# Scores of the new samples as rows, softmax on 104 partitions, and a new order of ScalarE's and DVE's work in the r, k, v blocks

**Trace summary.** The page is one execution under the profiler, slowest core; times in us unless marked ns, Lnnn a source line. Parts: engine busy times, 40 slices in busy tenths (PEclk is TensorE's granted clock), DMA queues, the critical chain, the costliest instruction groups (busy, mean ns, idle before and its releaser), DMA issues.

```text
span 2391.7 us, 57924 instructions
## 1 busy us (share of the span) xinstructions
PE 2356.3 (99%) x23350; PEld 2324.5 (97%) x23350; DVE 1460.2 (61%) x1996; ACT 985.5 (41%) x1270; POOL 83.1 (3%) x137
## 2 busy tenths in 40 slices
PE   7999999999999999999999999999999999999999
PEld 7999999999999999888899999999999999999999
DVE  6555455555557586666766786766555555545554
ACT  5333334333334543445322345544343333333333
POOL 0000000000003100000000000020000000000000
PEclk9999999999999999899999999999999999999999
DMA  6666566555555844333423635755555555555555
GB/s 235 202 225 210 181 224 238 176 185 183 177 168 185 274 156 166 116 115 124 161 87 103 223 130 165 237 183 179 182 184 179 182 182 178 184 181 181 178 169 172
DMA packets 123043, 428.26 MB, mean 179 GB/s; under 512 B 14344, under 2 KB 20616, under 8 KB 122000
## 3 DMA queue, kind: packets, MB, share of 16 engines
q1 hardware_dynamic: 117504, 393.49, 50.1%
q0 software_dynamic: 5392, 32.61, 4.1%
HBM read 415.17 MB, written 21.33 MB: 183 GB/s over the span
## 4 chain that ended last, share of the span: by engine, by line
PE 92%; DVE 3%; ACT 2%; DVEq 1%; issue 1%; DMA 0%; SPq 0%; ACTq 0%
PE bank L263 29%; PE bank L264 29%; PE bank L265 28%; PE bank L1231 3%; DVE wlo L236 2%; ACT whi L230 1%; ACT rkv L662 0%; DMA x<-in_x 0%; DVE kkey L1070 0%; PE bank L1387 0%; PE bank L1560 0%; PE bank L1425 0%; DVE cum L1082 0%; PE bank L1367 0%; PE bank L1273 0%
## 5 line engine op out<-in xcount | busy, mean ns | idle before, releaser
L236 DVE TENSOR_TENSOR wlo<-raw,whi 128x1024 fp32r<-128x1024 f32 (+3 forms) x794 | 913.8, 1155 | 644.1 <-ACT whi L230 642.1
L263 PE MATMUL bank<-hhi,whi 128*128 128x264 f32 x4048 | 1169.1, 289 | 13.4 <-DVE hlo L299 12.2
L230 ACT ACTIVATE whi<-raw 128x1024 fp32r<-128x1024 f32 (+3 forms) x794 | 792.7, 1001 | 883.4 <-PE bank L265 860.5
L264 PE MATMUL bank<-hlo,whi 128*128 128x264 f32 x4048 | 1152.4, 285 | 0.0
L265 PE MATMUL bank<-hhi,wlo 128*128 128x264 f32 x4048 | 1150.8, 284 | 0.0
L263 PEld LDWEIGHTS bank<-hhi,whi 128*128 128x128 f32 x4048 | 767.8, 190 | 25.4 <-DMA ones<-in_ones 12.2
L264 PEld LDWEIGHTS bank<-hlo,whi 128*128 128x128 f32 x4048 | 768.4, 190 | 0.9
L265 PEld LDWEIGHTS bank<-hhi,wlo 128*128 128x128 f32 x4048 | 764.4, 189 | 0.0
L263 PE MATMUL bank<-mhi,whi 128*128 128x264 f32 x1408 | 399.5, 284 | 0.0
L265 PE MATMUL bank<-mhi,wlo 128*128 128x264 f32 x1408 | 398.9, 283 | 0.0
L264 PE MATMUL bank<-mlo,whi 128*128 128x264 f32 x1408 | 398.9, 283 | 0.0
(11 more groups left out here) (272 smaller groups left out, 1688.4 us busy)
## 6 DMA issues: line engine op xcount, KB each, us to landing
raw<-in_weights SPq DMA_DIRECT2D x666, 512.0 KB, 3.3
raw<-in_weights SPq DMA_DIRECT2D x64, 384.0 KB, 3.1
out_skv<-in_cache POOLq DMA_DIRECT2D x16, 512.0 KB, 3.8
raw<-in_weights SPq DMA_DIRECT2D x32, 256.0 KB, 2.9
raw<-in_weights SPq DMA_DIRECT2D x32, 192.0 KB, 2.5
side<-stg POOLq DMA_DIRECT2D x18, 132.0 KB, 3.5
gates<-side POOLq DMA_DIRECT2D x1, 2376.0 KB, 13.0
x<-in_x SPq DMA_DIRECT2D x4, 528.0 KB, 6.7
```

What stands on the lines that cost most here:

```text
L230: act.activation(whi[:, u % RING, 0:n], raw[:, u % RING, 0:n], ACT.Copy).then_inc(hi_done, 1)
L236: dve.tensor_tensor(wlo[:, s, 0:n], raw[:, s, 0:n], whi[:, s, 0:n].bitcast(F32), ALU.subtract).then_inc(lo_done, 1)
L263: pe.matmul(bank[:, 0:T], hi, xhi[:, k], start=(k == 0), stop=False)
L264: pe.matmul(bank[:, 0:T], hi, xlo[:, k], start=False, stop=False)
```

**Starting point.**

| what | value |
|---|---|
| time, median of 3 runs | 2396.57 us (2394.09 to 2396.66) |
| span of the profiled execution | 2391.7 us |
| TensorE (PE) busy | 2356.3 us, 99% |
| VectorE (DVE) busy | 1460.2 us, 61% |
| ScalarE (ACT) busy | 985.5 us, 41% |
| chain that ended last | PE 92%, DVE 3%, ACT 2% |
| mean granted TensorE clock | 0.992 |

**Reference program.**

```python
def dilated_group_attention(q, k_ctx, v_ctx, n_past, window, dilation):
    ...
    s = f32(jnp.einsum('bthd,btjhd->bthj', q, kg)) * (ATT_HEAD_DIM ** -0.5)
    s = jnp.where(valid[None, :, None, :], s, NEG_INF)
    lse = jax.nn.logsumexp(s, axis=-1)
    p = jnp.exp(s - lse[..., None])
    o = jnp.einsum('bthj,btjhd->bthd', p.astype(v_ctx.dtype), vg)
...
    kk = kk / jnp.maximum(jnp.sqrt(jnp.sum(kk * kk, axis=-1, keepdims=True)), 1e-12)
```

**Change tried.** For the samples' scores, the queries are laid out as a block-diagonal matrix (`qd`) and are the stationary operand, the keys the moving one, so that scores come out as rows: four heads of 8 samples on 104 partitions, with 211 columns. The new key is copied into the cache's tile by ScalarE, so that its score needs no product of its own. `sample_rows` (the transposes into rows) is dropped, the maximum is taken from PSUM, and one exponent with a bias gives the sum as well. The values' steps move from the slots 5 to 9 to the slots 4 to 8. ScalarE takes the root of a key (`kkey`) right after its first split instead of behind the squares, and the exponents and scalings of the prompt's heads after the first and the second split of the step 11 + 3 hh. DVE makes the removal key ahead of its second split. The sums of squares 1 and 3 get another bank, and waits for earlier roots are loosened (`KK_FREE`).

```diff
+ROWS = 32 * (HPG - 1) + DEC
+SOFF = [at + g for g, at in enumerate(KOFF)]
+NSCORE = NKEYS + len(KEYS)
+KK_BANK = (0, 3, 0, 3, 0, 0, 0, 0)
+KK_FREE = (0, 0, 1, 2, 3, 5, 6, 7)
...
+        kca = put("kca", at_x, [DEC, 2 * NSCORE])
+        qd = put("qd", at_x + 13504, [AT, DEC * DEC])
+        ss = put("ss", at_d + 34464, [NSCORE])[0:ROWS]
...
@@ -693,6 +697,12 @@
 
             for m in range(3 * RT):
                 hi("rkv", m, 0)
+                if 3 <= m < 3 + RT:
+                    t = m - 3
+                    act.wait_ge(kk_ss, t + 1)
+                    act.activation(kkey[:, t], A4[KK_BANK[t]][:, 0:T], ACT.Sqrt).then_inc(kk_root, 1)
+                if 11 <= m <= 20 and m % 3 == 2:
+                    exp_act(m // 3 - 3)
                 if m:
                     rkv_shift(m - 1)
                 if 2 <= m < 2 + RT:
@@ -702,57 +712,41 @@
                     if t >= 3:
                         act.wait_ge(kk_done, t - 2)
                     act.activation(fk[:, t % 3], iclr[:, t], ACT.Identity, scale=pp("ka", t, 1), bias=nka[:, t:t + 1])
-                if 3 <= m < 3 + RT:
-                    t = m - 3
-                    act.wait_ge(kk_ss, t + 1)
-                    act.activation(kkey[:, t], A4[0][:, 0:T], ACT.Sqrt).then_inc(kk_root, 1)
                 hi("rkv", m, 1)
+                if 11 <= m <= 20 and m % 3 == 2:
+                    scaled(m // 3 - 3)
                 if m == 2:
+                    act.wait_ge(cache_in, 112)
+                    act.wait_ge(q_add, 2 * AT)
+                    for g in range(3):
+                        ins_ = act.activation(new_keys(g), qkv[:, AT + 2 * g:AT + 2 * g + 2, SEQ:T], ACT.Copy)
+                    ins_.then_inc(key_in, 1)
                     act.wait_ge(u_pe, 1)
                     for q in range(3):
                         ins_ = act.activation(kvs[:, 2 * q:2 * q + 2], A4[1 + q][0:DEC, :].rearrange("b (t p) -> b t p", p=SEQ),
                                               ACT.Copy)
                     ins_.then_inc(u_act, 1)
-                elif m == 3:
-                    act.wait_ge(u_pe, 2)
+                elif m == 4:
+                    act.wait_ge(u_vec, 2)
+                    act.activation(ss, A4[1][0:ROWS, 0:NSCORE], ACT.Exp, scale=SCALE, bias=smx[:, 1:2], accum_out=smx[:, 2:3])
+                    act.drain()
+                    act.sem_inc(u_act, 1)
+                elif m == 5:
+                    act.wait_ge(u_pe, 3)
                     for g in range(3):
                         nk = KEYS[g]
-                        for p in range(2):
-                            ins_ = act.activation(
-                                sct[0:nk, g, p::2],
-                                A4[3 - p][0:nk, g * 32:g * 32 + 32].rearrange("p (h b) -> p h b", b=DEC)[:, p::2],
-                                ACT.Copy, scale=SCALE)
+                        ins_ = act.activation(pts[0:nk, g * HPG:g * HPG + HPG],
+                                              A4[1][0:nk, g * P:g * P + P].rearrange("p (h b) -> p h b", b=32)[:, :, 0:DEC],
+                                              ACT.Copy)
                     ins_.then_inc(u_act, 1)
-                elif m == 4:
-                    act.wait_ge(u_pe, 3)
-                    for q in range(2):
-                        act.activation(ss[:, 2 * q:2 * q + 2, 0:NKEYS],
-                                       A4[1 + q][0:DEC, 0:2 * NKEYS].rearrange("b (h n) -> b h n", n=NKEYS), ACT.Copy)
-                    act.activation(ss[:, :, NKEYS:], A4[3][0:DEC, 0:A_HEADS].rearrange("b (g h) -> b h g", h=HPG),
-                                   ACT.Copy, scale=SCALE).then_inc(u_act, 1)
-                elif m == 5:
-                    act.wait_ge(u_vec, 2)
-                    act.activation(ss, ss, ACT.Exp).then_inc(u_act, 1)
-                elif m == 7:
-                    act.wait_ge(u_pe, 4)
-                    for g in range(3):
-                        nk = KEYS[g]
-                        act.activation(pts[0:nk, g], A4[3][0:nk, g * 32:g * 32 + 32].rearrange("p (h b) -> p h b", b=DEC),
-                                       ACT.Copy)
-                    act.activation(pnew[:], A4[1][:, 0:AT * DEC].rearrange("p (t b) -> p t b", b=DEC), ACT.Copy
-                                   ).then_inc(u_act, 1)
-                elif m == 9:
+                elif m == 8:
                     act.wait_ge(vtok_pe, 1)
                     for q in range(3):
                         ins_ = act.activation(vtok[:].rearrange("p q n -> p (q n)")[:, 512 * q:512 * q + 512], A4[1 + q][:],
                                               ACT.Copy)
                     ins_.then_inc(vtok_done, 1)
                 for hh in range(HPG):
-                    if m == 10 + 3 * hh:
-                        exp_act(hh)
-                    elif m == 11 + 3 * hh:
-                        scaled(hh)
-                    elif m == 12 + 3 * hh:
+                    if m == 12 + 3 * hh:
                         probs_act(hh)
                     elif m == 14 + 3 * hh:
                         values_act(hh)
...
@@ -927,40 +921,43 @@
                     out_of_psum("rkv", m - 1)
                 if m < 2:
                     rotated(2 * AT - 2 + m)
-                elif m == 2:
+                if m == 0:
+                    dve.memset(qd[:], 0.0)
                     dve.drain()
-                    dve.tensor_tensor(pnew[:], qkv[:, 0:AT, SEQ:T], qkv[:, AT:2 * AT, SEQ:T], ALU.mult).then_inc(u_vec, 1)
-                elif m == 5:
-                    dve.wait_ge(u_act, 3)
-                    dve.tensor_reduce(smx, ss, AX.X, ALU.max)
-                    dve.drain()
-                    dve.tensor_tensor(ss, ss, wide, ALU.subtract).then_inc(u_vec, 1)
+                    dve.tensor_copy(qd[:, :, ::DEC + 1], qkv[:, 0:AT, SEQ:T]).then_inc(u_vec, 1)
                 for hh in range(HPG):
                     if m == 11 + 3 * hh:
                         dve.wait_ge(exp_done, hh + 1)
                         dve.reciprocal(rl[:], ls[:]).then_inc(sum_done, 1)
                 if m in DECAYED_AT:
                     decayed(DECAYED_AT[m])
+                if m in REMOVAL_AT:
+                    removal_key(REMOVAL_AT[m])
                 lo("rkv", m, 1)
                 if m:
                     rkv_mixed(m - 1)
                 if m in SUMS_AT:
                     decays(SUMS_AT[m])
-                if m in REMOVAL_AT:
-                    removal_key(REMOVAL_AT[m])
-                if m == 5:
-                    dve.wait_ge(u_act, 4)
-                    dve.tensor_reduce(smx, ss, AX.X, ALU.add)
+                if m == 3:
+                    dve.wait_ge(u_pe, 2)
+                    dve.tensor_reduce(smx[:, 0:1], A4[1][0:ROWS, 0:NSCORE], AX.X, ALU.max)
                     dve.drain()
-                    dve.reciprocal(smx, smx)
+                    dve.tensor_scalar(smx[:, 1:2], smx[:, 0:1], -SCALE, None, ALU.mult).then_inc(u_vec, 1)
+                elif m == 4:
+                    dve.wait_ge(u_act, 2)
+                    dve.reciprocal(smx[:, 2:3], smx[:, 2:3])
                     dve.drain()
-                    dve.tensor_tensor(ss, ss, wide, ALU.mult).then_inc(u_vec, 1)
-                elif m == 8:
-                    dve.wait_ge(u_act, 5)
-                    dve.wait_ge(u_pe, 5)
-                    dve.tensor_tensor(pnew[:], pnew[:], qkv[:, 2 * AT:3 * AT, SEQ:T], ALU.mult)
-                    dve.drain()
-                    dve.tensor_tensor(ob[:, :, SEQ:T], pnew[:], A4[2][:, 0:AT * DEC].rearrange("p (t b) -> p t b", b=DEC),
+                    dve.tensor_scalar(ss, ss, smx[:, 2:3], None, ALU.mult).then_inc(u_vec, 1)
+                elif m == 5:
+                    dve.wait_ge(u_act, 3)
+                    for odd in range(2):
+                        ins_ = dve.tensor_tensor(pnew[:, odd::2], qkv[:, 2 * AT + odd:3 * AT:2, SEQ:T],
+                                          A4[1 + odd][:, 3 * P:3 * P + AT * DEC].rearrange("p (t b) -> p t b", b=DEC)[:, odd::2],
+                                          ALU.mult)
+                    ins_.then_inc(u_vec, 1)
+                elif m == 6:
+                    dve.wait_ge(u_pe, 4)
+                    dve.tensor_tensor(ob[:, :, SEQ:T], pnew[:], A4[1][:, 0:AT * DEC].rearrange("p (t b) -> p t b", b=DEC),
                                       ALU.add).then_inc(u_vec, 1)
...
@@ -1040,7 +1037,9 @@
                 h_dve(2, n, i)
             walk(dve, "out", add)
 
-        wide = smx.unsqueeze(2).to_broadcast([DEC, HPG, NKEYS + 3])
+        def new_keys(g):
+            at, n = 2 * SOFF[g], KEYS[g] + 1
+            return kca[:, :, at + n - 1:at + 2 * n:n].rearrange("p b j -> p j b")
...
@@ -1282,13 +1281,11 @@
                     new_rows()
                 elif m == 3:
                     sample_scores()
-                elif m == 4:
-                    sample_rows()
-                elif m == 7:
+                elif m == 5:
                     sample_columns()
```

(92 more changed lines are left out.)

**Effect.** Run time went down by 1.1%.

The kernel took 2370.08 us (median of 4 runs, 2366.43 to 2372.91) against 2395.33 us before on the same chip (2392.62 to 2396.66): a ratio of 0.9891, with a 95% interval of 0.9877 to 0.9905. That is 25 us less. The profiled execution took 2369.65 us, and its span is 2367.8 us, 23.9 us shorter than the span before.

The account below looks back on a forecast made before the run. TensorE was taken to bound the kernel where the change acts; 6.2 (root waits) + 5 (low clock) + 2 (prompt's heads) + 1.9 (transposes) + 0.8 (clock after scores), about 16 us, gave 2381 us, range 2372 to 2391.

Parts of the forecast that it names:

- the term of the prompt's heads: Scaling the prompt's heads before the copies of values, without stalling ScalarE ahead of a split, saves perhaps 2 of 5.3 us.
- The removal keys: DVE's removal keys ahead of its second split: given no saving, named only as the danger that makes low parts late.
- The low clock: Lower granted clock after the two root waits, 5 us lost; after the samples' scores 1.7 us, counted half, 0.8.
- The two waits for roots: TensorE's waits for ScalarE's roots, 3.6 us at sums of squares and 2.6 at the prompt's first scores, both gone: 6.2 us.
- The scores: The samples' 192 score matmuls on TensorE, streaming up to 129 columns but loading only 8, stay about the old 7.2 us.
- 1.9 us of transposes: On TensorE the transposes of the samples' scores into rows go, saving 1.9 us.
- The way to a slower kernel that was named: DVE's low parts late: TensorE starves about 2 us in each of eight steps, clock costs 5 more; ends near 2402 us.

**Why the prediction was wrong.**

The direction was right, and so was the mechanism of most terms; the size was too small: about 16 us (2381 us, range 2372 to 2391) were forecast, and 25 us came (2370.1 us). The main cause of the gain is the new order of ScalarE's and DVE's work: that order alone, put into the old kernel, took 2371.1 us, while the samples' rows alone took 2398.6 us, no less than the 2396.0 us before. In the r, k, v stage the change saved 27.7 us by the profile; 3.5 us behind the stage, which were not foreseen, went the other way, so that the time lies closer to the forecast than its terms do.

- The step that failed most is the term of the prompt's heads. It was put at "perhaps 2 of the 5.3 us" that TensorE waited for the scaled exponents. All 5.3 us went, and 2.0 of another 2.7 us of waits for DVE's masked scores, which the sum had left out; the 13 blocks of these heads became 8.0 us shorter. With the exponents and scalings alone put back, these blocks gave all of it back (8.5 us). The prediction named both what the place does, the copies of values that no longer stand ahead of the scaling and the stall of ScalarE ahead of a split, but the second was priced far too low. The copies are 0.9 us per head; the exponent waited 5 us for the maximum, the split, DVE and the shift came only after it, and from the exponent to the end of the scaling it was 8.2 us in place of 4.6.
- The removal keys (DVE's reciprocal and products for an RWKV key, 3.5 us each) were put at nothing: the prediction named their new place only as a danger. With them alone put back behind DVE's second split the kernel took 2385.0 us, 14.9 more than with the change: the blocks 5 to 10 took 9.4 us more and the blocks 11 to 23 took 3.5. DVE and ScalarE waited for each other there (DVE 28.5 us for ScalarE's high parts in the blocks 3 to 10, and 14.6 with the change), and TensorE for what came late: 2.7 us for the squares of a key, 1.7 us for the samples' probabilities. Over the whole r, k, v stage the exponents' place was worth 10.0 us and the removal keys' 13.0, about 1.5 us of each being a longer low clock behind the values that neither touches; undoing both and the roots cost 23.9.
- The low clock was mis-sized: 5 us behind the two waits for roots and 0.8 behind the scores were counted, from means over 10 us that held only a part of each stretch. Three of four stretches in the blocks 3 to 10 are gone, each 6.8 us at 1.2 GHz, which is 3.4 us each or 10.2 together.
- The two waits for roots, 6.2 us, went as forecast. No kernel with the roots in their new place had one: not with the removal keys put back, not with the exponents put back, and not with the new order alone, which keeps the old bank and the old waits of the sums of squares. The place of the roots by itself wasn't tried.
- The scores were put at "about the old 7.2 us" and were busy for 3.5. Before, the loads of up to 128 columns filled 7.0 of the 7.2 us; now a load has 8 columns, and the heads' products run at the same time on separate tiles of the array (30 ns for a pass of 129 columns, where a transpose that streams 128 takes 125). TensorE stood still for 1.2 us among them, so that they take 4.7 us from first to last. With the 1.9 us of transposes that went and the low clock that stayed away, the blocks 3 and 4 became 6.9 us shorter where 2.7 had been counted.
- Not foreseen at all: 3.5 us were given back behind the stage, where TensorE stood still for 5.6 us at the start of the chunks (the RWKV mixer's work on 64 tokens of the prompt at a time, among the blocks of the gates). The rows take 33 matmul passes out of the program, and the packet with TensorE's next instructions then came 10.6 us into a block, near the end of a load of 2 MB, and not 0.6 to 2.1 us in, ahead of it, as in both kernels without the rows; TensorE went on 1.4 us after it had landed. With 16 small matmuls (32 passes) added, to make the program about as long as it was, the packet came at 1.0 us and the kernel took 2363.4 us. So the rows are worth about 7 us by the blocks (30.7 saved against 23.6 with the order alone), and in the change as it stands they lose that again. With the load split in parts and nothing else, the stall was 1.7 us and the packet came at 6.8 us: the load explains a part of the delay, the place in the program the rest.
- The way to a slower kernel that was named, DVE too late with the low parts, didn't happen. In the blocks 3 to 10 DVE's waits for ScalarE's high parts fell from 28.9 to 14.6 us, and TensorE waited for no low part.

**What to carry to other kernels.**

Where an engine's program mixes a stream that feeds the bound engine with side work, put the stream's step ahead of any wait of the side work, and put long side work where the engine would wait for the stream anyhow. Price such a wait with all that stands behind it in the program, on the other engines too, and with the low clock after it, stretch by stretch. After any change in the number of TensorE's instructions, look at the first dense burst that follows for idle time without a releaser beside a large load, before the change itself is blamed or praised.

**What the runs showed of the hardware.**

- TensorE's instructions came in packets of 16,384 bytes; the page of the profile lists 117 packets and 1.92 MB for that queue. In the changed kernel, between 989 and 1115 us, the trace has 222 to 283 instructions of TensorE from one packet to the next. The Trainium skill, page "Advanced Engine Details and Errata", section "ISA Cache", gives a cache line of 16 KB, 256 instructions; the packets agree. In the chunks of the changed kernel the packets follow each other by 3.3 to 8.3 us, with one gap of 12.8 us where the state's load lies. Block 2 of the gates, where the chunks start, took 11.6 to 15.4 us in the three kernels in which the next packet came in its first 2.1 us, and 19.2 to 21.3 us in the four in which it came after 10.6 to 12.4 us; with the load in parts it came at 6.8 us, and the block took 15.1 us.
- Every stall of TensorE over 1 us that has no releaser ended 1.2 to 1.4 us after such a packet had landed. This holds for the stall at the start of the chunks and for the 1.2 to 1.3 us in the scores, which stand before the same pass in all six kernels with the rows.
- The same instructions gave low clock of different length: behind the values' products it lasted 6.8 us in the profiles of the change and of the rows alone, and 10.2 us in those of four kernels that do the same there. That is 1.7 us of time between two profiles that no change explains.
